# A bidirectional DeltaNet encoder block: the first two key tiles projected in turn by depth pairs, input halves made before the squares

### Which function is being tuned?

```python
n = rms_norm(h, g_mix[i])
proj = n @ w_in[i]                        # 512 tokens, 1024 features
(b_a, c_a, x_a, qkv, z, beta_f, beta_b, alpha_f, alpha_b, gate_a, gate_dn) = split(proj)
y_a = c_a * dwconv_centred(b_a * x_a, conv_a[i])
qkv = silu(dwconv_centred(qkv, conv_qkv[i]))
q, k, v = split(qkv)                      # 4 heads of 128
q = l2_norm(q) * HEAD_K ** -0.5
k = l2_norm(k)
g_f = -exp(a_log_f) * softplus(alpha_f + dt_bias_f)      # g_b alike
bt_f = sigmoid(beta_f)                                    # bt_b alike
o = gated_delta_rule(q, k, v, g_f, bt_f) + flip(gated_delta_rule(flip(q), ..., flip(bt_b)))
#   inside, for each chunk of 64 tokens:
#   t_inv = (eye + strict(kb @ k.T) * decay) ** -1, then a scan over the chunks
o = rms_norm(o, g_dn_norm[i]) * silu(z)
h = h + (sigmoid(gate_a) * (y_a @ w_a_out) + sigmoid(gate_dn) * (o @ w_dn_out)) @ w_o
h = h + square(relu(rms_norm(h) @ w_ff1)) @ w_ff2
h = h + sigmoid(rms_norm(h) @ w_pg) * (p @ w_pp)
out = rms_norm(h)
```

### What was edited?

At the start the order of the steps is new. ScalarE and VectorE make the high and low halves of the input first, and the squares of all but the first pair of depths follow after them; VectorE adds the squares, where GpSimd did. The first slab, which holds the weights of key tiles 0 and 1, arrives in two halves by depth, where it came by tile, the second of them ahead of the third part of the input; its splits are made in four pieces (tile by half of the depth). TensorE takes tiles 0 and 1 in turn by pairs of depths, with the sums of squares ahead of the last pair of tile 1. The eight steps of the small product (gates) stand behind these two tiles in one run, where they were spread through tile 2, and the gates' first elementwise part follows directly. Further on, the turns of the value tiles into token order stand three units later in their tile, the root of the key lengths is taken ahead of make_k, and 14 units are filled in ahead of the inverse in place of 12.

```diff
     ahead = [("split", i + 1)] if 0 < i < KV_TILES - 1 and i != H + 1 else []
     early = [("tokens", i - 2)] if i >= H + 2 else []
     late = [("tokens", i - 1)] if 2 < i <= H else []
-    return [*units[:2], *ahead, *early, *units[2:7], *late, *units[7:], ("kv_norm", i), ("kv_conv", i)]
-
-
-
-
-START_FILL, INVERSE_FILL, MAPS_FILL, SCAN_FILL = 12, (2, 1), 1, 2
+    return [*units[:2], *ahead, *units[2:5], *early, *units[5:7], *late, *units[7:], ("kv_norm", i), ("kv_conv", i)]
+
+
+
+
+START_FILL, INVERSE_FILL, MAPS_FILL, SCAN_FILL = 14, (2, 1), 1, 2
 OWN_MAPS = NB
 MAPS_AT = {0: 0, OWN_MAPS: 1, 1: 2, 2: 3, 3: 4}
 
 
 def make_schedule():
 
-    s = [("squares", 0), ("split", 0), ("squares", 1), ("squares", 2), ("squares", 3), ("split", 1)]
-
-    beside = {1: {1: [("sums",)], 5: [("norm",), ("kv_norm", 0), ("kv_conv", 0), ("own_norm",)], 7: [("small", 0), ("small", 1)]},
-              2: {k: [("small", k + 2)] for k in range(KD - 2)},
-              3: {1: [("make_ident32",)], 3: [("tokens", 0)], 5: [("tokens", 1)], 7: [("spread", 0), ("spread", 1), ("gate_sums",)]},
+    s = [("two_parts", 0), ("square", 0), ("first_split", 0, 0), ("first_split", 1, 0), ("two_parts", 1),
+         ("first_split", 0, 1), ("first_split", 1, 1), ("two_parts", 2), ("two_parts", 3), *(("square", j) for j in range(1, 4))]
+    for k in range(0, KD, 2):
+        s += [("kv", i, k + n) for i in range(2) for n in range(2)]
+        if k == KD - 2:
+            s[-2:-2] = [("sums",)]
+    s += [("small", 0), ("small", 1), ("norm",), ("split", 2), *(("small", k) for k in range(2, KD)),
+          ("kv_norm", 0), ("gates_in",), ("kv_norm", 1), ("kv_conv", 0), ("kv_conv", 1), ("own_norm",)]
+
+    beside = {3: {1: [("make_ident32",)], 3: [("tokens", 0)], 5: [("tokens", 1)], 7: [("spread", 0), ("spread", 1), ("gate_sums",)]},
               4: {1: [("decay", 0), ("decay", 1)]}}
-    for i in range(H):
+    for i in range(2, H):
         steps = project(i)
-        if i == 0:
-            del steps[-2:]
         if i == 2:
-            steps[-2:] = [("gates_in",), ("kv_norm", i), ("kv_conv", i), ("log_decays",)]
+            steps.append(("log_decays",))
         for st in steps:
             s.append(st)
...
-    s += [("key_factors",), ("make_k", 0), ("make_k", 1)]
+    s += [("key_factors",), ("key_roots",), ("make_k", 0), ("make_k", 1)]
     upto(("kv_norm", H))
     s += [("split", H + 2), ("seed",), ("level", 1), ("first_inverse",), ("key_lengths",)]
     fill(START_FILL)
...
             (first, second), (from_first, from_second) = (
-                [t.rearrange("p (k n) -> p k n", k=KD)[:, :, i * P:(i + 1) * P] for i in range(2)]
-                for t in (slab(0), stream[0]))
+                [t[:, i * (SLAB // 2):(i + 1) * (SLAB // 2)] for i in range(2)] for t in (slab(0), stream[0]))
             for i in range(4):
                 sp.dma_start(xn[:, 2 * i:2 * i + 2, :], x_in[:, 2 * i:2 * i + 2, :]).then_inc(x_in_s[i], 16)
                 if i == 0:
                     sp.dma_start(first, from_first).then_inc(head_s, 16)
+                elif i == 1:
+                    sp.dma_start(second, from_second).then_inc(slab_s[SLOT[0]], 16)
             sp.dma_start(masks[:, 0:P], masks_in[:, 0:P]).then_inc(ident_s, 16)
-            sp.dma_start(second, from_second).then_inc(slab_s[SLOT[0]], 16)
+            load(1)
             sp.dma_start(masks[:, P:], masks_in[:, P:N_KEPT]).then_inc(masks_in_s, 16)
-            load(1)
...
             def kv(i, k):
 
-                if k == 0:
+                if i < 2:
+                    if k % H == 0:
+                        pe.wait_ge(flo_s, 2 * (k // H) + i + 1)
+                    pe.wait_ge(nlo_s, k + 1)
+                elif k == 0:
                     wait_split(pe, i)
-                    if i >= 2:
-                        pe.wait_ge(kvn_s, i - 1)
-                if i == 0:
-                    pe.wait_ge(nlo_s, k + 1)
+                    pe.wait_ge(kvn_s, i - 1)
...
-            def squares(j):
+            def two_parts(j):
...
                 act.wait_ge(x_in_s[j], 16)
                 for k in (2 * j, 2 * j + 1):
                     A(n_hi[:, k, :], xn[:, k, :], ACT.Copy, scale=gain(k)).then_inc(nhi_s, 1)
+
+            def square(j):
+                for k in (2 * j, 2 * j + 1):
                     if k > SQ_BUFS:
                         act.wait_ge(ssq_s, k - SQ_BUFS)
                     A(sq_x[:, 0 if k == 0 else 1 + (k - 1) % SQ_BUFS, :], xn[:, k, :], ACT.Square).then_inc(sqx_s, 1)
+
+            def first_split(i, h):
+                if h == 0:
+                    act.wait_ge(head_s, 16)
+                else:
+                    wait_slab(act, 0)
+                A(by_depth(kv_hi, i)[:, depths(h)], kv_weights(i)[:, depths(h)], ACT.Copy).then_inc(fhi_s, 1)
 
...
-            def squares(j):
-
+            def two_parts(j):
+
+                if j == 0:
+                    dve.wait_ge(cols_in_s, 16)
+                    w16 = cols[:, C_W16:C_W16 + KD * 16].rearrange("p (k n) -> p k n", k=KD)
+                    V.tensor_tensor(w16, w16, over(small_cols(C_GMIX, KD), 16), ALU.mult).then_inc(w16_s, 1)
                 for k in (2 * j, 2 * j + 1):
                     dve.wait_ge(nhi_s, k + 1)
                     V.scalar_tensor_tensor(n_lo[:, k, :], xn[:, k, :], gain(k), n_hi[:, k, :].bitcast(F32), ALU.mult,
                                            ALU.subtract).then_inc(nlo_s, 1)
+
+            def square(j):
+
+                for k in range(max(2 * j, 1), 2 * j + 2):
+                    dve.wait_ge(sqx_s, k + 1)
+                    if k > 1:
+                        dve.wait_ge(ssq_s, k - 1)
+                    V.tensor_tensor(sq_x[:, 0, :], sq_x[:, 0, :], sq_x[:, 1 + (k - 1) % SQ_BUFS, :], ALU.add)\
+                        .then_inc(ssq_s, 1)
+
+            def first_split(i, h):
+                dve.wait_ge(fhi_s, 2 * h + i + 1)
+                V.tensor_tensor(by_depth(kv_lo, i)[:, depths(h)], kv_weights(i)[:, depths(h)],
+                                by_depth(kv_hi, i)[:, depths(h)].bitcast(F32), ALU.subtract).then_inc(flo_s, 1)
 
...
-                for k in range(max(2 * j, 1), 2 * j + 2):
-                    pool.wait_ge(sqx_s, k + 1)
-                    if k > 1:
-                        pool.wait_ge(ssq_s, k - 1)
-                    G.tensor_tensor(sq_x[:, 0, :], sq_x[:, 0, :], sq_x[:, 1 + (k - 1) % SQ_BUFS, :], ALU.add)\
-                        .then_inc(ssq_s, 1)
-
```

More of the change, by code:

```diff
@@ L52 @@
 KV_TILES = 2 * KV_SLABS
-VECTOR_SPLITS = tuple(range(KV_TILES))
 SQ_BUFS = 2
@@ L309 @@
     USE[_s] = sum(SLOT[_o] == SLOT[_s] for _o in SLOT) - 1
-    _last = SCHEDULE.index(("split", 2 * _s + 1)) if _s < KV_SLABS else LAST_USE[_s][0]
+    _last = LAST_USE[_s][0] if _s >= KV_SLABS else \
+        SCHEDULE.index(("split", 2 * _s + 1) if _s else ("first_split", 1, 1))
     FREE_FROM.append((_last, SLOT[_s], _s))
@@ L463, in encoder_block @@
             "head0_landed"))
-        khi_s, klo_s, klv_s, kv_s, tap_s, conv_s, silu_s = (sem(n) for n in (
-            "kv_hi_made", "kv_lo_made", "kv_lo_made_by_vector", "kv_tile_done", "centre_tap", "kv_convolved", "kv_silu"))
+        fhi_s, flo_s, khi_s, klo_s, kv_s, tap_s, conv_s, silu_s = (sem(n) for n in (
+            "first_hi_made", "first_lo_made", "kv_hi_made", "kv_lo_made", "kv_tile_done", "centre_tap", "kv_convolved", "kv_silu"))
         tok_s, kcopy_s, vcopy_s, ksq_s = (sem(n) for n in ("kv_turned", "k_copied", "v_copied", "k_squared"))
@@ L546, in wait_split, with by_depth, depths @@
         def wait_split(eng, i):
[L548 to L553, removed]
+            if i < 2:
+                eng.wait_ge(flo_s, 3 + i)
+            else:
+                eng.wait_ge(klo_s, i - 1)
+        def by_depth(t, i):
+            return t[:, i % 2, :].rearrange("p (k n) -> p k n", k=KD)
+        def depths(h):
+            return slice(h * H, (h + 1) * H)
         def kv_psum(i):
@@ L1096, in split @@
             def split(i):
[L1097 to L1103, removed]
+                wait_slab(act, i // 2)
+                act.wait_ge(kv_s, i - 1)
+                A(by_depth(kv_hi, i), kv_weights(i), ACT.Copy).then_inc(khi_s, 1)
             def kv_conv(i):
@@ L1137, in gate_sums, with key_roots @@
                     .then_inc(ecol_s, 1)
-            def key_lengths():
+            def key_roots():
                 act.wait_ge(ksum_s, 1)
@@ L1308, in final @@
                 A(row_t[:, 1:2], row_t[:, 0:1], ACT.Sqrt).then_inc(froot_s, 1)
-            parts = {"squares": squares, "norm": norm, "split": split, "kv_conv": kv_conv, "tokens": tokens,
-                     "gates_in": gates_in,
-                     "gate_sums": gate_sums, "key_lengths": key_lengths, "decay": decay, "join": join, "first_inverse": first_inverse,
+            parts = {"two_parts": two_parts, "square": square, "first_split": first_split, "norm": norm, "split": split,
+                     "kv_conv": kv_conv, "tokens": tokens, "gates_in": gates_in,
```

(14 more changed lines are left out.)

### What does the profiler show before the change?

The page is one execution under the profiler, slowest core; times in us unless marked ns, Lnnn a source line. Parts: engine busy times, 40 slices in busy tenths (PEclk is TensorE's granted clock), DMA queues, the critical chain, the costliest instruction groups (busy, mean ns, idle before and its releaser), DMA issues.

```text
span 329.5 us, 5783 instructions; the slowest of 8 cores (321.9 to 329.5 us)
## 1 busy us (share of the span) xinstructions
PE 279.6 (85%) x2482; PEld 174.4 (53%) x2482; DVE 124.3 (38%) x264; ACT 104.5 (32%) x226; POOL 20.4 (6%) x26
## 2 busy tenths in 40 slices
PE   0659999993699999899999999988899986877753
PEld 0649999793699856446575555643333322212212
DVE  1593548598646363144327333220210000000222
ACT  4650359944504421652321115310212100000141
POOL 1480003000000100000031000000000000000000
PEclk9985999998579999999979999999999999879996
DMA  7999021030030099967193899999999999999900
GB/s 173 299 350 331 39 74 60 0 129 0 2 129 2 15 327 305 346 289 258 68 306 140 263 303 334 341 346 344 349 342 352 334 341 330 330 352 333 348 14 32
DMA packets 13193, 74.40 MB, mean 226 GB/s; under 512 B 1264, under 2 KB 3952, under 8 KB 4720
## 3 DMA queue, kind: packets, MB, share of 16 engines
q1 hardware_dynamic: 13168, 74.03, 66.4%
HBM read 73.77 MB, written 0.26 MB: 225 GB/s over the span
## 4 chain that ended last, share of the span: by engine, by line
PE 55%; DMA 21%; DVE 13%; ACT 8%; issue 2%; SPq 1%; DVEq 0%; ACTq 0%
PE dense L990 21%; DMA ring_b<-stream 10%; DMA ring_c<-stream 8%; PE extra L787 7%; PE dense L719 4%; DMA xn<-x_in 3%; PE dense L720 3%; PE dense L721 3%; PE extra L845 3%; DVE n_lo L1342 3%; PE extra L889 2%; PE dense L1006 2%; PE extra L819 2%; PE extra L732 1%; PE extra L879 1%
## 5 line engine op out<-in xcount | busy, mean ns | idle before, releaser
L719 PE MATMUL dense<-n_hi,kv_hi 128*128 128x264 f32 x128 | 43.6, 341 | 15.0 <-DVE kv_lo L553 12.2
L720 PE MATMUL dense<-n_lo,kv_hi 128*128 128x264 f32 x128 | 39.6, 309 | 0.0
L721 PE MATMUL dense<-n_hi,kv_lo 128*128 128x264 f32 x128 | 39.6, 309 | 0.0
L719 PEld LDWEIGHTS dense<-n_hi,kv_hi 128*128 128x128 f32 x128 | 27.4, 214 | 17.4 <-DVE kv_lo L553 13.0
L990 PE MATMUL dense<-ring_b,k_t 128*64 128x512 f32 x88 | 26.5, 597 | 2.4 <-DMA ring_b<-stream 1.4
L720 PEld LDWEIGHTS dense<-n_lo,kv_hi 128*128 128x128 f32 x128 | 27.6, 215 | 0.3 <-issue 0.2
L721 PEld LDWEIGHTS dense<-n_hi,kv_lo 128*128 128x128 f32 x128 | 27.4, 214 | 0.0
L990 PE MATMUL dense<-ring_a,k_t 128*64 128x512 f32 x72 | 24.8, 594 | 0.6 <-issue 0.6
L990 PE MATMUL dense<-ring_b,k_tok 128*64 128x512 f32 x56 | 19.0, 597 | 4.9 <-DMA ring_b<-stream 4.9
L990 PE MATMUL dense<-ring_a,k_tok 128*64 128x512 f32 x48 | 20.6, 677 | 2.3 <-DMA ring_a<-stream 2.3
L990 PE MATMUL dense<-ring_a,n_own 128*64 128x512 f32 x72 | 20.2, 610 | 1.6 <-ACT conv_t L1256 1.6
(11 more groups left out here) (302 smaller groups left out, 455.4 us busy)
## 6 DMA issues: line engine op xcount, KB each, us to landing
ring_b<-stream SPq DMA_DIRECT2D x29, 1024.0 KB, 15.2
ring_a<-stream SPq DMA_DIRECT2D x28, 1024.0 KB, 14.5
ring_c<-stream SPq DMA_DIRECT2D x6, 1024.0 KB, 14.0
a_wide<-stream SPq DMA_DIRECT2D x3, 1024.0 KB, 17.7
xn<-x_in SPq DMA_DIRECT2D x4, 528.0 KB, 9.6
ring_a<-stream SPq DMA_DIRECT2D x2, 512.0 KB, 8.9
masks<-masks_in SPq DMA_DIRECT2D x1, 800.0 KB, 12.4
h_t<-x_own SPq DMA_DIRECT2D x1, 256.0 KB, 11.7
```

The costliest lines, as they stand in the source:

```text
L719: mm(o, kv_hi[:, i % 2, w], n_hi[:, k, t], start=first_k, stop=False)
L720: mm(o, kv_hi[:, i % 2, w], n_lo[:, k, t], start=False, stop=False)
L721: last = mm(o, kv_lo[:, i % 2, w], n_hi[:, k, t], start=False, stop=last_k)
```

### How fast was the old version?

| | |
|---|---|
| time, median of 3 runs | 329.96 us (328.89 to 331.4) |
| the profiled execution | 331.32 us, span 329.5 us on core 2 |
| spans of the 8 cores | 321.9 to 329.5 us |
| PE / DVE / ACT / POOL busy | 279.6 / 124.3 / 104.5 / 20.4 us |
| HBM read | 73.77 MB, mean 225 GB/s over the span |

### What did the forecast say?

Until the weights stream takes over, it took a chain through TensorE and, at every tile, VectorE's and ScalarE's splits and convolutions as the bound. 330 - 7 (start) - 4 (first value tile) = 319 us, range 313.5 to 325.5 us.

### Did it help?

New time over old: 0.989, so faster.

The change made the kernel faster, by about a third of what was forecast. Over 19 runs of each kernel the median is 326.41 us, against 330.29 us for the kernel before; the ratio is 0.989 with a 95% interval of 0.9862 to 0.9918. The profiled execution took 325.45 us (331.32 us before). The forecast was 319 us, 313.5 to 325.5 us.

A forecast was written before the change was run, and what follows sets the result against it.

The forecast's parts named there:

- TensorE starts earlier, waits for nothing in the first two tiles, and leaves them near 26 us: Key tiles 0 and 1: TensorE starts about 1 us earlier, has no waits, leaves near 26 us instead of near 36.5.
- The cause that the forecast gave for the slow halves: Input low halves at the start: one per 1.75 us because ScalarE's squares, waiting for GpSimd's adds, stand between them.
- Tile 2's norm comes 7 us earlier: Start of the kernel: VectorE's norm of key tile 2 comes at about 41 us, 7 us earlier than before.
- That the low clock goes with the waits: First tiles: after TensorE's waits the clock falls, 54 matmuls in 8 us at 0.50 of full speed.
- the forecast's counter-case: Narrow products and split waits drop the clock again, VectorE crowds, inverse slips, tail keeps its dates: 331 us; within 1% 0.07.
- 3 us at the first value turn: The 8.0 us wait for the first value tile's SiLU: three more units fill about 2 us, moved table load about 1.
- 1 us for the higher clock: Behind the first value tile's SiLU wait: a higher clock gives another 1 us.
- the 4 us of the forecast: Second place, the first value tile's SiLU wait: 3 us from the wait and 1 us for the higher clock behind it.
- The dense tail moves along: Dense tail: it starts when TensorE frees slots and nothing streams at the earlier times, so it shifts with the gains.
- The sum: Whole kernel: 330 - 7 - 4 = 319 us, from the start's 7 us and the value turn's 4 us.

The follow-up runs named there:

- the start alone: Changed kernel with value turns after two units, key lengths' root behind the first inverse and 12 filling units again: 331.66 us against 333.02 us, ratio 0.9911.
- the chain lightened as a whole: Changed kernel with norms of tiles 0 and 1 directly behind the factor, gates' first part just ahead of tile 2's norm, own norm in tile 6: 328.52 us.
- the repeat of the change: The whole change run again, unaltered, beside new runs of the kernel before on its chip: 330.31 us against 331.21 us, ratio 0.9974.
- the middle part alone: Kernel before with value turns three units later, key lengths' root ahead of make_k and 14 filling units: 332.09 us (four runs) against 333.02 us.
- the own norm late: Changed kernel with VectorE's own norm moved from behind the convolutions of tiles 0 and 1 to tile 6's fifth unit: 330.68 us against 333.02 us, ratio 0.9879.

### Why was the prediction right in its direction and wrong in its size?

**The main cause of the measured outcome.** The new start makes the kernel faster; two things took back most of the forecast. TensorE left the first two key tiles 6.8 us earlier, but the RMS factor came only 2.9 us and VectorE's norm of tile 2 (the step that applies this factor to the third key tile; tiles are counted from 0) only 3.5 us earlier. And the time is that of the slowest core: a late one that also stays long at half clock behind the value turn (TensorE's turn of the first value tile into token order). With the start alone the ratio was 0.991 (0.987 to 0.996), with all of the change 0.989 (0.986 to 0.992) in one series and 0.997 (0.994 to 1.001) in another; there the mean core gained 2.9 us and the slowest 0.9 us. In the one pair of traces on the first chip the mean core gained 6.8 us and the slowest 5.8 us.

**"TensorE starts earlier, waits for nothing in the first two tiles, and leaves them near 26 us": nearly right.** The first product came at 11.5 in place of 12.1 us in the mean, the waits for low halves were gone, and the tiles ended at 27.7 us. On two of the eight cores TensorE still waited there, 1.1 and 0.4 us for the sum of the squares. The cause that the forecast gave for the slow halves, ScalarE's squares standing between them, was not what paced them at the end: before the change the last high halves were ready 0.9 to 2.7 us before VectorE took them up, and VectorE itself was busy 1.8 us with each low half while GpSimd added squares, 0.77 us with each after the change.

**"Tile 2's norm comes 7 us earlier": the step that failed first.** It came 3.5 us earlier in the mean. Of the 3.5 us missed, 2.2 are the base. The forecast started from 48.4 us, which is the date on the core that the profile page showed, the slowest of eight, whose clock had been at half from about 23 to 33 us; the mean was 46.2 us, and the three cores whose clock was full in that stretch were at 44.1 to 44.8 us. The rest, 1.3 us, is the date after the change, 42.7 us where 41.4 was forecast (48.4 less 7). Tile 2 itself ended at 41.9 us on TensorE, where 38 to 40 was forecast. The factor could not follow the tiles: its squares were added up at 23.6 us, no earlier than before (22.8), TensorE's sums over them ended at 25.9 us (28.5 before), and the product that spreads the factor began at 28.9 us (30.7). Behind the factor little was gained: to the norm of tile 2 it was 13.2 us on every core before and 12.5 us in the mean after. There VectorE and ScalarE alternate through two convolutions, and from the norm of tile 1 to that of tile 2 it was 8.2 us on every core. With VectorE's norm of the core's own tokens (1.7 us) taken out of that stretch the distance stayed: a wait of 1.65 us for ScalarE stood in its place. With the chain lightened as a whole the distance fell by 0.8 us, the norm came no earlier, and TensorE's tile 2, entered at half clock, was waited for by 1.05 to 2.27 us. So two bounds lie close together, and easing the first alone gave little; easing the second was not tried.

**That the low clock goes with the waits, which the dates of the forecast assume: wrong.** The low stretch moved behind the two tiles, as the forecast's counter-case had it: after the change all eight cores had a mean clock between 0.50 and 0.90 from 32 to 36 us. The clock fell during the run of narrow products or just behind it (core 7, and for a few us core 3, had met half clock already before it), on core 4 with TensorE busy throughout and without a wait. From leaving the first two tiles to the end of tile 2 TensorE took 14.2 us in the mean, where it had taken 11.8 us; only 1.2 us of the difference is work that had stood earlier (the product that spreads the RMS factor). On core 7, at half clock through the whole run, the gates' step that follows it also held VectorE: the norm of tile 1 came 3.0 us behind that of tile 0, against 1.2 us on four cores. Spreading the narrow products through tile 2 was no cure: the kernel took 342.5 us against 333.0 us, because TensorE then waited 3.7 us and went through tile 2 at half clock in about 20 us, where the kernel before took 11.

**"3 us at the first value turn": right in the wait, too high in the gain; "1 us for the higher clock": wrong.** The wait fell from 8.03 to 4.56 us on every core, 3.5 us less. But the first join of the inverse moved only 1.5 us closer to the norm of tile 4 (16.0 in place of 17.5 us), because the units put in front of it are work that had stood behind it. Part of that came back at a place that the forecast did not name: the stretch behind the scan, from its first state to the one that the core keeps, took 30.3 in place of 32.0 us in each of the six traces with 14 units ahead of the inverse, and 32.0 us with the start alone. So in the pair of traces the mean core gained 3.5 us up to the norm of tile 2 and 3.3 us behind it; that the second figure comes near the 4 us of the forecast is in part luck. The clock fell at that wait all the same. From the norm of tile 4 to that of tile 7 there were two kinds of core, 2.3 us apart before (about 38.3 and 40.5 us); after the change they lay 3.4 to 5.7 us apart (31.4 to 33.7, and 37.1 us). In both traces of the change the cores that ended last had drawn the long stretch, and the latest core at the norm of tile 7 lay 6.3 and 4.9 us behind the mean, where it had been 3.2 us before. That the narrow products of the joins, entered at half clock, keep it there is borne out by the kernel with 18 in place of 14 units ahead of the inverse: with five wide units between turn and joins all eight cores took 29.6 to 29.9 us. That kernel fell to half clock later, on six cores, and took 339.8 us; the two cores that did not fall were the fastest.

**"The dense tail moves along": right.** In the pair of traces 36.7 MB had been loaded at 200 us before and 38.9 MB after, in the mean of the cores; at the 340 GB/s of the tail 2.2 MB are 6.4 us, and the mean span fell by 6.8 us.

**The sum was made on one core.** In the mean of the cores the pair of traces gives 6.8 us of the 11 forecast. On its slowest cores it gives 5.8 us, and less the 2 us by which its two executions lie apart from their medians, the 3.9 us that the series of runs shows. The forecast range ended at 325.5 us, 0.9 us too early.

What stays open: on the two other chips several changed kernels ran in part at a clock of 0.81. In the tail this hardly moved the mean end in the repeat of the change (95.0 us from the first residual to the store, 94.7 us in the first trace of it), but it may have cost the kernel with the middle part alone up to 3 us (97.7 us). The repeat also had it near the start, on all eight cores, and there the norm of tile 2 came 1.7 us later than in the first trace; this may be why the mean core gained less in that series, and it was not tested. No trace of the kernel before was taken on these chips. Its mean granted clock over the runs used was 0.941 beside the repeat and 0.956 beside the kernel with 18 units, whose trace shows no 0.81 on the same chip, so the kernel before was probably not free of it. The changed kernel had 0.930 in the repeat and 0.956 in the first series; whether it meets this level more often was not settled.

### What carries over to other kernels?

Read the base of a sum from all cores, not from the slowest one alone: the same event lay up to 5 us apart between cores, and the slowest had its low clock where the change acts. Where engines alternate, look for the second bound before pricing the first; here one lay close behind the other. Once all narrow products of the start stood in one run, the clock fell there. Behind a wait that lets the clock fall, wide products brought it back sooner here than narrow ones, though the kernel built that way lost more at a later place; so ask for each wait that remains what TensorE runs right after it, since the worst core sets the time.

### What did the runs show of the hardware?

- The same kind of instruction stream ran at either of the two clock levels, by the level at which it was entered: wide products with narrow ones between them kept 0.50 for 18 us with TensorE busy for 17.8 of them, and 1.00 when entered at 1.00. The Trainium skill (TensorE: Matmul & The Clock Gate, What's actually happening) has the default state throttled and activity releasing it; here 17.8 us of busy TensorE, as the windows count it, went by at 0.50.
- The clock also fell without an idle TensorE: on core 4 after the change it went to half at 29.4 us, in a run of narrow products, with TensorE busy for all of the 9 us from 20 to 29 us.
- Under a third level, 0.81, full windows of 25 us ran in the tail, and the jobs there took 9.25 us for 7.6 us. The Trainium skill (TensorE: Matmul & The Clock Gate, Seeing it yourself) names a current limiter that takes a whole die to 13/16 of the clock; the 0.81 agrees with it in level, not in extent, and the cause was not tested. It came in pairs of cores: with the own norm late, cores 0, 1, 4 and 5 had it from 235 to 275 us and cores 2, 3, 6 and 7 did not, though each die holds four. Core 0 and then core 2, of one die:

```profile
235.00:275.00 40.00, 40.00 (x158) 12.97 (x156) 3.45 (x9) 5.34 (x9) 0.00 (x0) 0.81 1.00 339
235.00:275.00 40.00, 37.55 (x170) 12.34 (x166) 3.55 (x9) 5.34 (x9) 0.00 (x0) 1.00 1.00 341
```

- VectorE's input low halves took over twice as long beside GpSimd's adds. On core 4 before, six took 9.49 us, the first of them 0.75 us and the last four 1.8 us each; on core 7 after, with GpSimd idle, two took 1.44 us, about 0.77 us each.

```profile
12.50 9.49 DVE L1342 SCALAR_TENSOR_TENSOR n_lo<-xn,cols,n_hi 128x528 fp32r<-128x528 f32 x6
```

```profile
15.09 1.44 DVE L1360 SCALAR_TENSOR_TENSOR n_lo<-xn,cols,n_hi 128x528 fp32r<-128x528 f32 x2
```
